# Reordering one tile of a gated attention and spatial-gating layer on eight cores

**Profiler page.** How to read it: one execution, slowest core, us unless ns; L and a number is a source line. 1 busy time by engine, 2 the same in 40 slices (tenths; PEclk the granted TensorE clock), 3 DMA queues, 4 the chain that set the end, 5 groups by cost and what they waited for, 6 DMA issues and landing times.

```text
span 5384.4 us, 67909 instructions; the slowest of 8 cores (5335.7 to 5384.4 us)
## 1 busy us (share of the span) xinstructions
PE 4711.2 (87%) x21777; PEld 2168.0 (40%) x22190; DVE 2142.3 (40%) x2140; ACT 1569.4 (29%) x2538; POOL 1641.1 (30%) x1233
## 2 busy tenths in 40 slices
PE   1898789889899888999888889888998888899897
PEld 0343344344444344444444434344443444444343
DVE  1423444335343453444335343353443435442352
ACT  0322232223323323333223322323323223322222
POOL 0325143141422414233141422414233141421412
PEclk9999899999999999999999999999999999999998
DMA  7899888765654645545564564645556455554533
GB/s 162 166 202 209 182 216 231 205 214 158 189 183 172 214 154 182 173 180 195 175 179 158 189 187 164 206 151 187 169 180 210 164 175 165 187 175 180 189 133 118
DMA packets 146724, 973.19 MB, mean 181 GB/s; under 512 B 24144, under 2 KB 24144, under 8 KB 30544
## 3 DMA queue, kind: packets, MB, share of 16 engines
q1 hardware_dynamic: 132992, 884.66, 49.4%
q0 software_dynamic: 13392, 84.15, 9.9%
HBM read 945.91 MB, written 106.99 MB: 196 GB/s over the span
## 4 chain that ended last, share of the span: by engine, by line
PE 62%; DMA 15%; DVE 8%; POOL 5%; issue 5%; ACT 4%; DVEq 0%; SPq 0%; POOLq 0%; ACTq 0%
PE ps L497 15%; PE ps L476 15%; PE ps L406 15%; PE ps L418 9%; DMA r_s<-sb_stt 4%; DMA sb_wr<-w_s 4%; DMA sb_xtm<-xtok 3%; POOL sb_sA L872 3%; PE ps L377 2%; PE ps L506 2%; DVE sb_ys L717 2%; POOL sb_qT L883 2%; DVE sb_ys L713 2%; DMA sb_wr<-w_all 2%; DMA w_s<-sb_wr 1%
## 5 line engine op out<-in xcount | busy, mean ns | idle before, releaser
L406 PE MATMUL ps<-sb_hT,sb_wr 128*128 128x512 bf16 x7986 | 1816.1, 380 | 11.9 <-DMA sb_wr<-w_all 1.0
L497 PE MATMUL ps<-sb_am,sb_wr 128*128 128x512 bf16 x4016 | 983.9, 397 | 242.4 <-ACT sb_am L560 201.8
L406 PEld LDWEIGHTS ps<-sb_hT,sb_wr 128*128 128x128 bf16 x8192 | 798.0, 98 | 950.3 <-issue 12.1
L476 PE MATMUL ps<-sb_am,sb_wr 128*128 128x512 bf16 x4016 | 887.7, 379 | 37.1 <-DVE sb_am L804 30.2
L497 PEld LDWEIGHTS ps<-sb_am,sb_wr 128*128 128x128 bf16 x4096 | 410.6, 101 | 779.1 <-issue 347.0
L418 PE MATMUL ps<-sb_wr,sb_hT 128*128 128x512 bf16 x2048 | 481.9, 399 | 168.6 <-DMA sb_wr<-w_s 157.2
L912 POOL TENSOR_TENSOR sb_acc<-sb_acc,sb_sq 128x512 f32<-128x512 f32 x240 | 319.5, 1331 | 984.4 <-ACT sb_sq L635 984.3
L476 PEld LDWEIGHTS ps<-sb_am,sb_wr 128*128 128x128 bf16 x4096 | 399.1, 98 | 518.6 <-issue 46.3
L917 POOL TENSOR_TENSOR sb_ys<-sb_ys,sb_spA 128x512 f32<-128x512 f32 x256 | 324.2, 1267 | 616.7 <-DVE sb_spA L726 616.6
L726 DVE TENSOR_TENSOR sb_spA<-ps,sb_th 128x512 f32<-128x512 f32 x256 | 177.1, 692 | 811.2 <-ACT sb_th L569 807.0
L702 DVE TENSOR_TENSOR sb_sB<-ps,sb_tab 128x512 f32<-128x512 f32 x160 | 109.8, 686 | 891.7 <-ACT sb_sA L546 891.7
(11 more groups left out here) (89 smaller groups left out, 3569.7 us busy)
## 6 DMA issues: line engine op xcount, KB each, us to landing
sb_wr<-w_s SPq DMA_DIRECT2D x533, 1024.0 KB, 7.3
sb_wr<-w_all POOLq DMA_DIRECT2D x75, 1024.0 KB, 14.0
sb_xtm<-xtok SPq DMA_DIRECT2D x65, 1024.0 KB, 7.4
sb_xs<-xwin SPq DMA_DIRECT2D x64, 1024.0 KB, 6.9
sb_xs<-xres SPq DMA_DIRECT2D x64, 1024.0 KB, 7.8
yout<-sb_ys SPq DMA_DIRECT2D x64, 1024.0 KB, 6.0
w_s<-sb_wr SPq DMA_DIRECT2D x38, 1024.0 KB, 14.4
sb_tab<-tab SPq DMA_DIRECT2D x16, 640.0 KB, 10.0
```

The costliest lines, as they stand in the source:

```text
L406: ins = pe.matmul(psum[k][:, :], lhsT=wslot(n)[:, kc, c0:c0 + 128], rhs=hT[:, kc, 0:512], start=(kc == 0), stop=(kc == 15))
L476: ins = pe.matmul(psum[k][:, :], lhsT=wslot(n)[:, kc, c0:c0 + 128], rhs=am[:, kc, :], start=(kc == 0), stop=(kc == 15))
L497: ins = pe.matmul(psum[k][:, :], lhsT=wslot(n)[:, kc, c0:c0 + 128], rhs=am[:, kc, :], start=(kc == 0), stop=(kc == 15))
```

**Timings so far.**

- time, median of 3 runs: 5406.26 us
- profiled execution, its own time: 5385.99 us
- its span, slowest core: 5384.4 us (all cores 5335.7 to 5384.4)
- TensorE busy: 4711.2 us, 87%
- VectorE busy: 2142.3 us, 40%
- ScalarE busy: 1569.4 us, 29%
- GpSimd busy: 1641.1 us, 30%
- first matmul of tile 0's v: 120.66 us after the start
- DMA share, 0 to 121 us and 121 to 446 us: 0.77 and 0.90

**Task.**

```python
def layer(x, p, pre_g, w_in, sink, ln_g, ln_b, ws, bs, w_out, post_g, w_pe, w_pg):
    h = rms_norm(x, pre_g)
    z = h @ w_in                       # 2048 -> 5632
    q, k, v, g_attn, u, vg, g_gmlp = jnp.split(z, IN_SPLITS, axis=-1)
    q, k = rope(q), rope(k)            # 8 query heads, 2 key heads of 128
    a = window_attention(q, k, v, sink) * jax.nn.silu(g_attn)   # |i-j| <= 128, softmax with a sink
    m = spatial_gating(gelu(u), gelu(vg), ln_g, ln_b, ws, bs) * jax.nn.silu(g_gmlp)
    # spatial_gating: u * (ws @ layer_norm(vg) + bs), in chunks of 128 tokens
    y = jnp.concatenate([a, m], axis=-1) @ w_out
    x = x + rms_norm(y, post_g)        # x1
    x = x + jax.nn.sigmoid(x @ w_pg) * (p @ w_pe)
    return x
```

**Change tried.** The order of a tile becomes: v, k, u, q; the previous tile's pg; vg and gg with attention; then each ga group with a spatial product; then the output projection. u is kept as eight bf16 heads (uu). x1 and its cast to bf16 (x1b) are steps of their own. Each gate is multiplied as soon as it is there: gg with u, ga with the attention output. The first output group takes its 16 chunks alternately from both halves of am. In tile 0 the row statistic comes from the transposed x: ScalarE squares the chunks, TensorE sums them against ones in f32, and the root and its reciprocal stay on the chip. SyncE's steps for x, the statistic, the table and the outputs stand at places of their own in the order. The core of the diff:

```diff
-        return {0: [("xres", t, 0), ("xres", t, 1), ("stat", t)], 2: [("rstat", t)],
-                3: [("x1", t, 0), ("xres", t, 2)], 5: [("x1", t, 1), ("xres", t, 3)],
-                7: [("x1", t, 2)], 9: [("x1", t, 3)]}
+        return {0: [("stat", t)], 1: [("rstat", t)], 3: [("x1", t, 0)], 4: [("x1", t, 1)],
+                5: [("x1b", t, 0), ("xsl", "xres", t, 2)], 6: [("x1b", t, 1), ("xsl", "xres", t, 3)],
+                7: [("x1", t, 2)], 8: [("x1b", t, 2)], 9: [("x1", t, 3)], 10: [("x1b", t, 3)]}
 
     def front(t):
         late = x1_steps(t - 1) if t > 0 else {}
         groups = [("v", t, 0), ("v", t, 1)] + ([("v", t, 2)] if t == 0 else [])
         groups += [("k", t, 0), ("k", t, 1)] + ([("k", t, 2)] if t == 0 else [])
+        groups += [("u", t, h) for h in range(8)]
         groups += [("q", t, h) for h in range(8)]
         yield weights(t, P_V)
         for i, g in enumerate(groups):
             if g == ("k", t, 0):
                 yield weights(t, P_K)
-            if g[0] == "q" and g[2] % 2 == 0:
-                yield weights(t, P_Q + g[2] // 2)
+            if g[0] in ("u", "q") and g[2] % 2 == 0:
+                yield weights(t, (P_U if g[0] == "u" else P_Q) + g[2] // 2)
             yield g
             yield from late.get(i, [])
 
@@ -103,45 +104,52 @@
             if f % 2 == 0:
                 yield weights(t, P_PG + f // 2)
             yield ("pg", t, f)
-            if f % 4 == 3:
-                yield ("out", t, f // 4)
+            if f in (5, 9, 13):
+                yield ("out", t, f // 4 - 1)
 
     def middle(t):
         nxt = t + 1 < NT
         yield ("p", t)
-        for j in range(16):
-            name = "ga" if j < 8 else "gg"
-            if j % 2 == 0:
-                yield weights(t, (P_GA if j < 8 else P_GG) + (j % 8) // 2)
-            yield (name, t, j % 8)
-            if j % 2 == 0:
-                yield ("qk", t, j // 2)
-            if j >= 3 and j % 2 == 1:
-                yield ("pv", t, (j - 3) // 2)
-            if nxt and j in (1, 4, 7, 10):
-                yield ("xst", t + 1, (j - 1) // 3)
-            if nxt and j == 11:
+        for i in range(24):
+            j = i % 8
+            if i in (0, 4):
+                yield weights(t, P_VG + 2 * (i // 4))
+                yield weights(t, P_VG + 2 * (i // 4) + 1)
+            if i >= 8 and i % 2 == 0:
+                yield weights(t, (P_GG if i < 16 else P_GA) + j // 2)
+            if i < 8:
+                yield ("vg", t, i // 4, i % 4)
+            else:
+                yield ("gg" if i < 16 else "ga", t, j)
+            if i >= 16:
+                yield ("sp", t, j)
+                yield ("um", t, j)
+            if i % 2 == 0 and i < 16:
+                yield ("qk", t, i // 2)
+            if i % 2 == 1 and 3 <= i <= 17:
+                yield ("pv", t, (i - 3) // 2)
+            if i == 8:
+                yield ("vgn", t)
+            if i == 1 and t > 0:
+                yield ("out", t - 1, 3)
+            if nxt and i == 2:
+                yield ("tab", t + 1)
+                yield ("xsl", "h", t + 1, 0)
+            if nxt and i == 3:
+                yield ("xsl", "h", t + 1, 1)
+                yield ("xtm", t + 1, 0)
+            if not nxt and i in (2, 3):
+                yield ("xsl", "xres", t, i - 2)
+            if nxt and i in (7, 10, 13, 16):
+                yield ("xst", t + 1, (i - 7) // 3)
+            if nxt and i in (8, 11, 14):
+                yield ("xtm", t + 1, (i - 5) // 3)
+            if nxt and i == 17:
                 yield ("xr", t + 1)
-        for half in range(2):
-            yield weights(t, P_VG + 2 * half)
-            yield weights(t, P_VG + 2 * half + 1)
-            for b in range(4):
-                yield ("vg", t, half, b)
-                if half == 0 and b == 1:
-                    yield ("pv", t, 7)
-        yield ("vgn", t)
-        for h in range(8):
-            if h % 2 == 0:
-                yield weights(t, P_U + h // 2)
-            if h >= 2:
-                yield ("sp", t, h - 2)
-            yield ("u", t, h)
-            if h >= 2:
-                yield ("um", t, h - 2)
-        yield ("sp", t, 6)
-        yield ("sp", t, 7)
-        yield ("um", t, 6)
-        yield ("um", t, 7)
+            if nxt and i == 18:
+                yield ("rst", t + 1)
+            if nxt and i == 22:
+                yield ("rB", t + 1)
...
-            if nxt and f in (1, 4, 7, 10):
-                yield ("h", t + 1, (f - 1) // 3)
+            if nxt and f in (1, 3, 5, 7):
+                yield ("h", t + 1, (f - 1) // 2)
+            if nxt and f in (2, 4):
+                yield ("xsl", "h", t + 1, f // 2 + 1)
+            if nxt and f in (6, 8):
+                yield ("xsl", "xres", t, f // 2 - 3)
 
     yield ("setup",)
-    yield ("xst", 0, 4)
-    for j in range(4):
-        yield ("xst", 0, j)
-    yield ("xr", 0)
-    yield ("h0",)
+    for c in range(4):
+        yield ("x0", c)
+    yield ("x0", 4)
+    yield ("r0",)
     for c in range(4):
         yield ("h", 0, c)
+    yield ("h0",)
     for t in range(NT):
         yield from front(t)
+        if t == 0:
+            yield ("bias",)
         if t > 0:
             yield from last(t - 1)
         yield from middle(t)
@@ -172,25 +186,22 @@
     for i in sorted(late):
         yield from late[i]
     yield from last(NT - 1)
+    yield ("out", NT - 1, 3)
...
-                        pe.wait_ge(*at("h", t, 3))
+                        if pair == 2:
+                            pe.wait_ge(*at("h0"))
                         blocks = (1 + 2 * pair, 2 + 2 * pair) if pair < 2 else (0,)
                         for i, b in enumerate(blocks):
                             for kc in range(16):
+                                if pair == 0 and i == 0 and kc % 4 == 0:
+                                    pe.wait_ge(*at("h", t, kc // 4))
...
-                        if c == 0:
-                            pe.wait_ge(*at("att", t, 7))
                         c0 = (c % 2) * 128
-                        for kc in range(16):
-                            if c == 0 and kc >= 8:
+                        for i in range(16):
+                            kc = i // 2 + 8 * (i % 2)
+                            if c == 0 and kc < 8:
+                                pe.wait_ge(*at("ga", t, kc))
+                            elif c == 0:
                                 pe.wait_ge(*at("um", t, kc - 8))
                             ins = pe.matmul(psum[k][:, :], lhsT=wslot(n)[:, kc, c0:c0 + 128], rhs=am[:, kc, :],
-                                            start=(kc == 0), stop=(kc == 15))
+                                            start=(i == 0), stop=(i == 15))
...
+                    if kind == "x0":
+                        c = step[1]
+                        pe.wait_ge(*at("onesf"))
+                        if c < 4:
+                            if c == 0:
+                                k, f = take("x0")
+                            for i in range(4 * c, 4 * c + 4):
+                                pe.wait_ge(*at("sq0", i))
+                                pe.matmul(psum[k][:, :], lhsT=onesf[:, :], rhs=sq[:, i % 2, :], start=(i == 0),
+                                          stop=(i == 15)).then_inc(*sig("mm", "x0", i))
+                        else:
+                            k, f = take("x0f")
+                            pe.wait_ge(*at("sq0", 16))
+                            for i in range(16):
+                                ins = pe.matmul(psum[k][:, 0:128], lhsT=onesf[:, :], rhs=xtm[:, i * 128:(i + 1) * 128], start=(i == 0),
+                                                stop=(i == 15))
+                            ins.then_inc(*sig("mm", "x0", 16))
...
-                    if kind == "setup":
+                    if kind == "x0":
+                        c = step[1]
+                        if c < 4:
+                            act.wait_ge(*at("xin%d" % c))
+                            for i in range(4 * c, 4 * c + 4):
+                                if i >= 2:
+                                    act.wait_ge(*at("mm", "x0", i - 2))
+                                act.activation(out=sq[:, i % 2, :], in_=ys[:, i, :], func=AF.Square).then_inc(*sig("sq0", i))
+                        else:
+                            act.wait_ge(*at("xs0", 0))
+                            act.activation(out=xtm[:, :], in_=xs[:, 0, :], func=AF.Square).then_inc(*sig("sq0", 16))
+                    elif kind == "r0":
+                        act.wait_ge(*at("eps"))
+                        act.wait_ge(*at("mm", "x0", 15))
+                        act.activation(out=rB[:, 0:512], in_=psum[of("x0")][:, :], func=AF.Sqrt, scale=1.0 / D,
+                                       bias=epsT[:, :]).then_inc(*sig("std0", 0))
+                        act.wait_ge(*at("mm", "x0", 16))
+                        act.activation(out=rB[:, 512:640], in_=psum[of("x0f")][:, 0:128], func=AF.Sqrt, scale=1.0 / D,
```

(150 more changed lines are left out.)

75 lines of the change are left out of this document (22 added, 53 removed).

**Effect.** Faster: a run takes 7.8% less time than it did.

The changed kernel takes 0.9217 of the time before, with a 95% interval of 0.9178 to 0.9257.

What follows compares the result with a forecast made beforehand. TensorE was taken to bound the kernel; 395 us of removed waits, less 20 us of lag, gave 5031 us. The forecast settled between that and about 4940 us, at 4985 us, range 4925 to 5065.

Steps and rivals of the forecast that it cites:

- The wait of the sigmoid projection for the bf16 x1: TensorE's largest wait, 201.8 us before: 175 us was to go, with only the last tile keeping its wait.
- the eight more groups in front: Eight u groups between the statistic and the sigmoid projection, said to add about 28 us of TensorE work per tile.
- x1 no longer sits beside the rotary work: Second reason for the 175 us at the sigmoid projection: the x1 passes no longer sit behind the rotary work.
- The wait of vg for weights: At the vg projection, 157.2 us before: 140 us off, as SyncE's wait comes behind the middle's last weight load.
- The waits of the output projection for its gated input (am) and of the spatial product for the normalized vg (nn): Waits of 30.2 and 25.4 us, said mostly to go as products run a group at a time: 40 us off.
- The start: The start's 109.4 us wait loses the trip through DRAM, but tile 0's transfers are dense: 40 us off.
- Lag of ScalarE and VectorE: Both near full for some 35 us per tile: a cost of 0 to 3 us per tile, 20 us in all.
- gelu and exp taking turns on ScalarE: Part of the 20 us lag: about seven more table loads of 1283 ns per tile on ScalarE.
- a figure of 4940 us for the work left over: Whole-kernel estimate: measured work left over, with 4 us of idle per tile, would give about 4940 us.
- the matmul work did not stay quite the same: On TensorE, the prediction claimed that the matmul work stays the same, so the gain is the idle time that goes.

**Why the prediction was right, and where one term was too small.**

The time was forecast at 4985 us, 421 us less, from the waits of TensorE that the new order would take away. It came out at 4979 to 4999 us, 0.9217 of before. **The main cause is as forecast: TensorE bounds the kernel, and the time that went is time in which it stood idle. On core 7, whose traces are complete, idle time fell from 645.6 to 246.4 us, 399.2 of the 418.5 us by which its span fell.** On the slowest cores it fell from 673.2 to 241.6 us. Point by point, on the slowest cores unless another is named:

- *The wait of the sigmoid projection for the bf16 x1, 175 of 201.8 us to go.* It fell to 21.1 us, 181 off, and what is left are 4 waits of the last tile, as forecast. Of the two reasons given, the eight more groups in front are the one that the runs support: with 20 groups in front the wait was 21.1 us whether u stood ahead of q or behind it (0.9217 and 0.9254 of the time before, with intervals that overlap). That x1 no longer sits beside the rotary work, the other reason, is worth nothing that these runs show. About a third of the wait has a cause that the forecast did not name: with the x1 passes and their casts made separate steps in the kernel before, and nothing else, it fell to 135.7 us. The u groups were never moved alone.
- *The wait of vg for weights, 140 of 157.2 us to go, because SyncE stood at the statistic's trip through DRAM.* None of it is left; waits for the casts of the first tiles are 20.8 us where they were 11.3. With SyncE's two waits for the statistic moved later in the kernel before, and nothing else, it went as well, and the time fell to 0.9636, some 195 us. This single step is nearly half of the whole gain. The trip was only part of what held SyncE: it stood 236.1 us for the write and 169.2 us for the statistic itself.
- *The waits of the output projection for its gated input (am) and of the spatial product for the normalized vg (nn), 40 of 55.6 us to go.* They fell to 14.9 + 2.3 = 17.2 us: 38 off. No run tests the reason by itself.
- *The start, 40 us.* The first v matmuls come 65.7 us earlier, and tile 1 starts 39.8 us earlier on core 2. The reason for the difference was named too: tile 0's transfers are dense, with the DMA engines busy 0.95 of the time from 85 to 345 us.
- *Lag of ScalarE and VectorE, 0 to 3 us per tile, 20 us in all.* This is the step that missed: the term was too small. The attention products waited 75.5 + 16.3 = 91.8 us for VectorE, 5.7 us per tile. The kernel before had 44.3 us of such waits, at the attention scores and the sums of the softmax, so the lag grew by 47.5 us net, more than twice the term. The forecast judged the load of the stretch (reciprocals, two products per gate, normalization) and left out how it is queued: the statistics and the four normalization passes stood as one block of 9 us in VectorE's queue, and in the tile looked at TensorE ran out of free PSUM banks behind it. With the four passes placed one behind each of four later groups, the same work left 9.6 us of this wait where 75.5 had been, and the time fell to 0.9094 of before, though the output projection then waited 37.9 us for VectorE instead of 17.2. The other half of the term, gelu and exp taking turns on ScalarE, shows no cost: ten table loads of 1283 ns per tile, about as many as forecast (seven more than two), and vg never waited for a gelu.
- *Why the sum still came out.* In part by luck. The removed waits less the lag gave 375 us, that is 5031 us; the forecast was then set 46 us lower, halfway to a figure of 4940 us for the work left over, whose terms it does not give. On core 7 the idle time fell by 399.2 us, 24 more than that sum, although the lag grew by 42.7 us there: the wait for x1 fell by 198.1 us (219.2 to 21.1). The busy time fell by 19.3 us, for which the sum had no term. Two things are in it. The f32 sums that give tile 0's statistic are new and take 23.5 + 3.8 = 27.3 us, so the matmul work did not stay quite the same; and the other matmuls took 46.6 us less, since fewer of them run behind a gap at a granted clock of 0.50 (the sigmoid projection's 4096 were busy 979.6 us before and 931.2 us after). That 24 and 19 us come close to the 46 us taken off by judgement is luck.

**What to carry to other kernels.**

When one engine issues loads in program order, look for the waits that stand in its queue ahead of them: here SyncE stood about 25 us per tile (236.1 + 169.2 us in 16 tiles) for a small statistic and its write to DRAM, which starved a projection, and two steps moved later gave 195 us. Hide a serial chain by counting the bounding engine's groups between its start and its consumer; the order inside that stretch made no difference that was measured here. When stages are merged onto an engine that is not the bound, sum its load, but also look for its longest uninterrupted block and compare it with the time that the PSUM banks in between last.

**What the runs showed of the hardware.**

A gap of TensorE costs more than its length. In the changed kernel, the busy time by window around the gap of one tile:

```profile
2093.00:2106.00 13.00, 13.00 (x62) 5.92 (x61) 8.45 (x10) 9.31 (x14) 5.31 (x6) 1.00 1.00 362
...
2111.00:2117.00 6.00, 0.81 (x3) 0.29 (x3) 5.48 (x6) 0.60 (x1) 0.00 (x0) 0.66 0.84 310
2117.00:2125.00 8.00, 7.80 (x23) 3.00 (x24) 7.24 (x8) 0.19 (x1) 0.00 (x0) 0.62 0.07 30
```

The last three columns are the granted clock, the DMA share and GB/s. The clock is 1.00 (2.4 GHz) up to 2112 us, through the gap of 1.55 us; it falls early in the gap of 4.83 us, is 0.50 (1.2 GHz) from 2113 to 2123 us, and is 1.00 again from 2125 us. The group of 16 matmuls that starts at 2118.43 us takes 5.96 us instead of 3.62. The Trainium skill, "TensorE: Matmul & The Clock Gate", Part 1, names these two levels, the lower for an array that has been idle; the trace agrees.

GpSimd's elementwise products depend on what VectorE does beside them. The rotary product of 128x512 f32 took 1845 ns before, when x1 passes with two SBUF inputs ran beside it on VectorE; 1266 ns with u ahead of q, when they did not; and 2014 ns with q put back in front. The Trainium skill, "GPSIMD Engine Reference", section 1 (Specifications), says that its SBUF interfaces are shared with VectorE, with contention when VectorE reads two SBUF inputs; these three numbers agree. The x1 passes themselves took 2391 and 2483 ns apart from the rotary work and 2812 and 3048 ns beside it.

A switch of ScalarE's tables cost the 1283 ns of the load and next to nothing more: the instruction before it ended at 2065.19 us, the load began at 2065.20 and the exp at 2066.50.

The granted clock also fell without a gap to explain it. From 345 to 450 us and from 600 to 750 us cores 4 and 5 of the changed kernel ran at 0.81, with core 5's TensorE busy 104.8 of 105 us in the first stretch, while core 7 had 0.98 and 0.94. What sets this is not shown; these two cores ended last, at 4977.3 and 4997.4 us.
